# The scan's block inverse with its second direction in the off-diagonal quarters of the PE array

### What is the reference?

```python
def step(s, inp):
    r_t, w_t, k_t, v_t, kk_t, a_t = inp
    sa = jnp.einsum('bhvk,bhk->bhv', s, kk_t)
    s = (s * w_t[:, :, None, :]
         - sa[..., :, None] * (kk_t * a_t)[:, :, None, :]
         + v_t[..., :, None] * k_t[:, :, None, :])
    return s, jnp.einsum('bhvk,bhk->bhv', s, r_t)

s_fin, ys = lax.scan(step, s0, xs, reverse=reverse)
```

### Which lines change?

Direction 0 keeps the diagonal quarters of the PE array (rows LOW to columns LOW, HIGH to HIGH). Direction 1 reads its operands from one half and writes its result to the other, and the products of both directions are issued alternately by one helper, `quarters`, after the waits of both. For that, direction 1's `ZZ` arrives with its halves swapped, so `inverses_in` makes four loads in place of one. In the last step, x1, the sum with `XX` of direction 1 is made in PSUM by a further product with the identity, and VectorE copies in place of adding. The first products wait for two tiles of `spread` in place of one for each direction.

```diff
         def inverses_in(m):
@@
-            sp.dma_start(base_rows, src).then_inc(base_loaded, 16)
+            swapped = slice(NB, 2 * NB)
+            sp.dma_start(base_rows[:, 0:NB], src[:, 0:NB]).then_inc(base_loaded, 16)
+            sp.dma_start(base_rows[HIGH, swapped], src[LOW, swapped]).then_inc(base_loaded, 16)
+            sp.dma_start(base_rows[LOW, swapped], src[HIGH, swapped]).then_inc(base_loaded, 16)
+            sp.dma_start(base_rows[:, 2 * NB:], src[:, 2 * NB:]).then_inc(base_loaded, 16)
@@ spread
-            pool.wait_ge(base_loaded, 16 * n + 16)
+            pool.wait_ge(base_loaded, 64 * n + 64)
@@ add_product
-                nc.vector.tensor_tensor(dst[:, d], heads3(B[d]), dst[:, d], ALU.add).then_inc(back_vector[d], 1)
+                if d and step == "x1":
+                    nc.vector.tensor_copy(dst[:, d], heads3(B[d])).then_inc(back_vector[d], 1)
+                else:
+                    nc.vector.tensor_tensor(dst[:, d], heads3(B[d]), dst[:, d], ALU.add).then_inc(back_vector[d], 1)
@@
+        def quarters(left, right, at=0, added=None):
+
+            for i in range(NB):
+                cols = slice(at + DH * i, at + DH * i + DH)
+                for rows, across in ((LOW, HIGH), (HIGH, LOW)):
+                    for d, out_rows in ((0, rows), (1, across)):
+                        add = d and added is not None
+                        m = nc.tensor.matmul(B[d][out_rows, cols], left[rows, d, i], ident[rows, rows] if right is None else right[rows, d, i],
+                                             start=True, stop=not add)
+                        if add:
+                            m = nc.tensor.matmul(B[d][out_rows, cols], ident[rows, rows], added[rows, d, i], start=False, stop=True)
+                        if i == NB - 1 and rows == HIGH:
+                            m.then_inc(back_products[d], 1)
@@ do, on TensorE
+            pe.wait_ge(base_spread, 4 * m + 2)
             for d in range(2):
-                pe.wait_ge(base_spread, 4 * m + d + 1)
                 pe.wait_ge(front_scalar[d], NFS * m + FS["m"])
                 if m:
                     pe.wait_ge(back_scalar[d], NBS * m)
-                head_products(B[d], MBD[m % 3][:, d], ZZ[:, d], back_products[d])
+            quarters(MBD[m % 3], ZZ)
@@
-                head_products(B[d], XX[:, d], AA[:, d], back_products[d])
+            quarters(XX, AA)
@@
-                head_products(B[d], MBD[m % 3][:, d], ZZ[:, d], back_products[d])
-                head_turns(B[d][:, NB * DH:2 * NB * DH], ZZ[:, d], back_products[d])
+            quarters(MBD[m % 3], ZZ)
+            quarters(ZZ, None, NB * DH)
@@
-                head_products(B[d], AA[:, d], XX[:, d], back_products[d])
+            quarters(AA, XX, 0, XX)
```

More of the change, by code:

```diff
@@ L612, in inverses_out @@
             if m:
-                sp.wait_ge(base_loaded, 16 * m)
+                sp.wait_ge(base_loaded, 64 * m)
             sp.wait_ge(base_steps, SUB_STEPS * m + SUB_STEPS)
@@ L1138, in by_head @@
             return m
-        def head_products(bank, left, right, s):
-            four(lambda i: by_head(lambda rows: bank[rows, DH * i:DH * i + DH], lambda rows: left[rows, i], lambda rows: right[rows, i]), s)
         def head_turns(bank, left, s):
@@ L1189, in do @@
             apply_chunk(chain, 1)
+            pe.wait_ge(base_spread, 4 * m + 4)
             for d in range(2):
                 pe.wait_ge(back_vector[d], NBV * m + BV["a0"])
-                pe.wait_ge(base_spread, 4 * m + d + 3)
-                head_products(B[d], XX[:, d], AA[:, d], back_products[d])
+            quarters(XX, AA)
             read_state(chain, 2)
```

### What did one profiled run look like?

How to read it: one execution, slowest core, us unless ns; L and a number is a source line. 1 busy time by engine, 2 the same in 40 slices (tenths; PEclk the granted TensorE clock), 3 DMA queues, 4 the chain that set the end, 5 groups by cost and what they waited for, 6 DMA issues and landing times.

```text
span 2037.3 us, 25929 instructions
## 1 busy us (share of the span) xinstructions
PE 1708.5 (84%) x8602; PEld 826.1 (41%) x8602; DVE 1325.5 (65%) x3435; ACT 632.1 (31%) x1490; POOL 1166.8 (57%) x1555
## 2 busy tenths in 40 slices
PE   7999999889878999899989777777777777777776
PEld 2544435777765644444444222222222222222222
DVE  1278873577756886566666666666666666766653
ACT  3245532356543432322222222222222222222221
POOL 2100012565544667766667777776777776777773
PEclk9999999999999999999999999999999999999999
DMA  7356645445457999999999999999999999999996
GB/s 259 97 192 230 213 134 168 125 128 130 116 182 251 354 377 406 405 405 406 405 406 409 409 409 410 409 409 397 409 409 410 409 409 381 403 409 409 409 409 243
DMA packets 282158, 659.72 MB, mean 324 GB/s; under 512 B 71248, under 2 KB 120496, under 8 KB 282032
## 3 DMA queue, kind: packets, MB, share of 16 engines
q0 software_dynamic: 150336, 552.67, 68.5%
q1 hardware_dynamic: 131696, 105.46, 17.3%
HBM read 635.49 MB, written 22.54 MB: 323 GB/s over the span
## 4 chain that ended last, share of the span: by engine, by line
DMA 36%; PE 19%; POOL 8%; issue 4%; DVE 3%; ACT 1%; SPq 0%; POOLq 0%; ACTq 0%; DVEq 0%
DMA arena<-in_peer_v_dram,arena 29%; PE banks L2045 11%; POOL arena L1623 8%; DMA arena<-in_peer_u_dram,arena 6%; PE banks L2066 3%; PE banks L559 2%; DVE arena L1985 2%; PE banks L1525 1%; DMA arena<-in_w_out_dram 1%; PE banks L2116 0%; POOL arena L1663 0%; PE banks L2074 0%; DVE arena L1957 0%; PE banks L1533 0%; ACT arena L1372 0%
## 5 line engine op out<-in xcount | busy, mean ns | idle before, releaser
L2045 PE MATMUL banks<-arena 128*128 128x512 f32 x1984 | 949.1, 608 | 246.6 <-DMA arena<-in_peer_v_dram,arena 228.2
L1985 DVE CUSTOM_DVE_ANT_0 arena<-arena,banks 128x1024 f32<-128x1024 f32 x512 | 623.3, 1220 | 394.0 <-DMA arena<-in_peer_u_dram,arena 394.0
L2045 PEld LDWEIGHTS banks<-arena 128*128 128x128 f32 x1984 | 347.5, 190 | 836.1 <-issue 465.2
L1623 POOL DMA_INDIRECT arena<-in_peer_v_dram,arena x504 | 473.3, 939 | 216.3 <-PE banks L2045 115.2
L1623 POOL DMA_INDIRECT arena<-in_peer_u_dram,arena x512 | 484.2, 946 | 185.6 <-issue 136.0
L1681 ACT ACTIVATE arena<-arena 128x128 f32<-128x128 f32 x496 | 190.4, 400 | 695.8 <-PE banks L2045 695.1
L1137 PE MATMUL banks<-arena 64*64 64x64 f32 (+1 forms) x2688 | 109.1, 232 | 14.3 <-POOL arena L791 6.5
L2656 PE MATMUL banks<-arena 128*128 128x512 f32 x224 | 111.3, 603 | 0.7 <-ACT arena L2314 0.7
L1137 PEld LDWEIGHTS banks<-arena 64*64 64x64 f32 x2688 | 96.5, 137 | 29.1 <-issue 12.9
L2752 PE MATMUL banks<-arena 128*128 128x512 f32 x192 | 86.7, 608 | 0.9 <-issue 0.9
L2066 PE MATMUL banks<-arena 128*128 128x384 f32 x256 | 85.5, 485 | 0.8 <-ACT arena L1372 0.8
(11 more groups left out here) (342 smaller groups left out, 2025.3 us busy)
## 6 DMA issues: line engine op xcount, KB each, us to landing
arena<-in_w_mod_dram SPq DMA_DIRECT2D x18, 1024.0 KB, 7.3
arena<-in_peer_wq_dram SPq DMA_DIRECT2D x16, 1024.0 KB, 12.8
arena<-in_w_in_dram SPq DMA_DIRECT2D x27, 512.0 KB, 7.9
arena<-in_peer_u_dram,arena POOLq DMA_INDIRECT x512, 16.5
arena<-in_peer_v_dram,arena POOLq DMA_INDIRECT x512, 16.5
arena<-in_w_mod_dram SPq DMA_DIRECT2D x3, 2048.0 KB, 11.4
bk_scratch<-arena POOLq DMA_DIRECT2D x8, 768.0 KB, 3.9
kr_scratch<-arena POOLq DMA_DIRECT2D x8, 768.0 KB, 6.0
```

Of the source, the lines that this page charges most:

```text
L1623: pool.indirect_dma_start(ring[:, j % RING, :], None, table, bass.IndirectOffsetOnAxis(ap=idx[:, hi % 4, j:j + 1].bitcast(U32), axis=0)).t ...
L1985: nc.vector.tensor_tensor_reduce(u_ring[:, j % RING, :], u_ring[:, j % RING, :], h2cur, 1.0, 0.0, ALU.mult, ALU.add, acts[:, h % 2, j:j + ...
L2045: m = nc.tensor.matmul(PO[h][:, :], diag[:, j % 4], v_ring[:, j % RING, 512 * h:512 * h + 512], start=hp == 0 and j == 0, stop=hp == HEADS ...
```

### How fast was the old version?

| | |
|---|---|
| the profiled execution's own time | 2038.9 us |
| its span | 2037.3 us |
| busy PE, DVE, ACT, POOL | 84%, 65%, 31%, 57% of the span |
| L1137 (all 64x64 products by head), PE | 2688 records, 109.1 us |
| scan, 345 to 605 us: mean of PE, DVE, ACT, POOL busy in 18 us | about 16, 13, 10, 10 us |
| inverses into `base_rows` (L623) | 12 issues, 128 KB each, 3.3 us to landing |
| chain that ended last | DMA 36%, PE 19%, POOL 8% |

### What did the forecast say?

The state's walk from chunk to chunk, with VectorE's L973 at its end, sets the scan's pace. 4 to 5 us lost to loads, 1 to 2 gained: plus 3, so 2039 us, 2032 to 2045 in 8 of 10 cases.

### Faster or slower?

New time over old: 1.0073, so slower.

The changed kernel takes 2052.95 us, the median of ten runs (2048.04 to 2056.38), against 2038.08 us before (2033.89 to 2039.54): ratio 1.0073, 95% interval 1.0062 to 1.0084, some 15 us slower. 2039 us was forecast, 2032 to 2045.

A forecast was written before the change was run, and what follows sets the result against it.

The forecast's parts named there:

- the loads make the first products about 2 us late: Ahead of spread: the last of four loads lands some 1.5 us later, and PE waits for two tiles: about 2 us.
- most blocks have room for it, with 1 us lost in three of them and 2 in the last: Scan blocks: most can absorb the 2 us delay, some cannot; about 1 us lost in each of three, 2 in the last.
- the shorter products gain almost nothing: Products beside VectorE's L973: z0 and t0's 64 records take 1.0 us less, but only 0.1 us moves the chunk's end.
- the 1 to 2 us forecast over twelve blocks: Total gain expected in the scan from the products in four quarters, over twelve blocks: 1 to 2 us.
- x1, the inverse's last step, stays as it was: In x1 direction 1 has as many products as both had, because of the sum by identity: nothing expected there.
- where 0.1 us was forecast: Chunk with z0 and t0: of 1.0 us saved on 64 records, only 0.1 us can move its end.
- the load of w_out, behind the same queue, ends the scan 1.5 us later: Behind the last L623: three more issues put w_out's load about 1.5 us later, overlapping with the last block's 2 us.
- The clock: PE's granted clock in the scan: the prediction has no term for it and names no size.

### Why was the prediction wrong?

The change was forecast to cost 3 us, and costs 15. (Of the 14 us by which the time of 2039 us was missed, 2 lie in its start: 2035.8 us was the median of three runs, and ten gave 2038.08.) The main cause is the four loads that stand where one stood, with what waits at their end: spread, GpSimd's step that writes the loaded inverses into the tiles of the products, and the first products, which wait for two of these tiles. In the kernel before, these loads and the wait for two tiles of spread, with none of the new products, took 2052.6 us against 2037.5, a ratio of 1.0063 (1.0043 to 1.0083; two of the five runs took 2046.2 and 2047.6 us); the whole change has 1.0073 (1.0062 to 1.0084). The kernel after with one load ahead of spread again, and the swapped quarter in two small loads aside, took 2045.8 us, ratio 1.0040: 7 of the 15 us came back.

Rows of the kernel before on which the account rests, of PE's timeline (L1137 at 402.42 and 422.88 us are the first products of two blocks, L1089 are the state's products, with which each chunk's step begins) and of SP's queue (the store of the last block's inverses):

```profile
402.42 1.15 PE L1137 MATMUL banks<-arena 64*64 64x64 f32 x32
...
409.17 0.69 PE L1089 MATMUL banks<-arena 128*64 128x64 f32 x16 [0.20 <-DVE arena L973]
...
413.64 0.69 PE L1089 MATMUL banks<-arena 128*64 128x64 f32 x16
...
420.35 0.69 PE L1089 MATMUL banks<-arena 128*64 128x64 f32 x16
...
422.88 1.15 PE L1137 MATMUL banks<-arena 64*64 64x64 f32 x32
...
584.28 0.57 SPq L615 DMA_DIRECT2D inv_scratch<-arena  x1
```

- **That the loads make the first products about 2 us late: right.** From the first load's issue to spread it is 5.4 us on average where it was 3.8, and the first products begin 1.3 us behind spread's start where 0.7 was the least. On splitting, the Trainium skill (Perfetto Trace Analysis, DMA Optimizations) says that smaller DMAs may let some transfers start sooner and, where the DMA engines are generally idle, the whole task end sooner. In this scan the DMA engines were busy half of the time (0.50 before), the consumer waited for all four parts on one queue, and the measured 3.8 to 5.4 us goes the other way.
- **That most blocks have room for it, with 1 us lost in three of them and 2 in the last: wrong, and this is the step that failed.** It judged each block by itself. But the loads lie on a round: spread, 13.2 us to the store of the next inverses, 2.35 us at least until that store lets the loads go (584.28 to 586.63 us), the loads, and spread again. With the shortest of the loads before (3.3 us) that makes 18.9 us, below the 20.5 us that a plain block's walk over its chunks takes (402.42 to 422.88 us). With 5.4 us it makes 20.9: the room of 1.6 us is gone, and what is lost in one block starts the next one late. The mean round grew from 20.86 to 22.11 us, 12.5 us over ten rounds, and PE's wait for spread from 6.5 us in four blocks to 21.9 in eleven. The sum of the legs accounts for 20.9 of the 22.1 us; the rest lies in the leg from the store to the first load, 3.4 us on average, not 2.35.
- **That the shorter products gain almost nothing: right, and the 1 to 2 us forecast over twelve blocks did not come either.** The 64 records went from 2.08 to 1.16 us, and the chunk's step from 4.47 (409.17 to 413.64 us) to 4.21 us (412.15 to 416.36 us), where 0.1 us was forecast; VectorE's last step of the chunk ended what was left. A whole undisturbed block after the change walks in 20.5 us (423.40 to 443.91 us), as before. That the four quarters work at once is what the Trainium skill states (TensorEngine Tiling (Array Packing), Key Properties: "Tiles operate independently"), and the trace agrees with 1.16 us.
- **That x1, the inverse's last step, stays as it was: missed by 0.3 us.** The chunk's step that holds it takes 7.04 us (416.36 to 423.40) where it took 6.71 (413.64 to 420.35), so that the gain of 0.26 us is given back in the same block.
- **That the load of w_out, behind the same queue, ends the scan 1.5 us later: wrong.** After the change the output products waited for no load; the scan itself had become later than that.
- **The clock was left out, a term put at nothing.** PE's granted clock fell to 1.2 GHz for 47.8 us of the scan, 10.3 before. Four of the walk's steps that fell into it took 5.70 to 6.08 us where 4.49 is usual, and in the last block, where the clock fell behind a wait of 3.67 us for spread, the output products came 20.6 us behind the start of spread, 18.2 before. The four loads alone, with the products of before, already brought it to 23.9 us. Two runs of the changed kernel had less of it and were no faster: 37.5 us and 2052.4 with the waits for spread filled by idle products, 30.7 us and 2052.2 with the first products of the two directions in turn. So the falls go with the late spread and are not shown as a cause by themselves.

Open: the parts do not add up. Four loads alone cost some 5 us (ratio 1.0023), with the wait for two tiles 13 (1.0063), yet taking that wait out of the changed kernel gave nothing back (2052.2 us). About half of the 8 us that stay without the four loads was traced to the two small loads (2040.2 us, ratio 1.0019); the other half, swapped operands, the sum by identity or the clock, wasn't separated. And the traces carry less of it with the products of before: the traced run with the four loads and two tiles lost 6.4 us in its ten rounds (21.50 less 20.86 each) and 3.9 in its last block (600.28 to 622.29 us, where 589.89 to 608.05 was), but 2.9 ahead of the first spread, about half of that before the first of the four loads was issued. In the mean rounds the loads' leg is 1.4 to 1.6 us longer wherever four loads stand; what differs is how much the leg from the store to the first load gives back: 1.0 us with the loads alone, 0.7 with two tiles, 0.3 in the whole change. Why, and so what the quarters themselves add, is not shown.

Open too: the share of the clock. No run took its falls away altogether, and from run to run the time goes with the clock even where the kernel is the same: the unchanged kernel took 2041.2 to 2043.3 us in the four runs with a mean granted clock of 0.985 or 0.986, and 2032.9 to 2035.3 in the seven with 0.993 or 0.994, some 1.1 us for each 0.001. The median clocks are 0.990 before and 0.983 after; at that rate, an estimate, up to 8 of the 15 us would come by way of the clock. How much does is not shown.

### What carries over to other kernels?

A load's lateness has room only if the room isn't on a round: follow the buffer once round to itself (spread, inverse, store, load, spread), add the shortest time of each leg, and set the sum beside the block's period before calling a delay hidden. Products that share the array better are worth nothing while another engine ends the step, and the operands that they need in a new place have a price on the queue that brings them.

### What did the runs show of the hardware that was not expected?

- Two small loads (16 KB each) behind a 128 KB load on the same queue made that load itself later: 3.5 to 3.7 us to landing in the four runs that have them, 3.3 us before.
- PE's clock fell without a single long stop. In the block around 460 us after the change PE worked at half clock behind a wait of 1.30 us for VectorE and one of 0.31. The kernel before has the same two waits twice, at 457 us with no fall and at 520 us with one. It kept its full clock behind a wait of 2.13 us in the last block, and with 3.67 us there after the change it fell.
- Idle products of 128x128 with 64 columns took 0.25 to 0.275 us each (nine in 2.22 us, four in 1.10), more than twice the 0.115 us that was reckoned, and 16 of them a block turned 2045.8 us into 2057.6.
- The same kernel's time follows its granted clock from run to run: with the four loads alone it took 2038.0 us at a mean clock of 0.991, and 2049.9 and 2050.1 at 0.986 and 0.985.
